# Hybrid attention and mixture-of-experts block: dense stages with 512 moving columns, merged branches turned on TensorE

## The chip, the cores and the metric

The kernel runs on one core of a Trainium2 chip. The metric is the device time of one execution in microseconds (us). Before the change three runs gave a median of 1998.59 us (1990.1 to 1998.81).

## What is computed

One block of a transformer on 256 tokens of width 2048, all in float32:

```python
h = rmsnorm(x, norm1_g)
p = h @ w_in                          # q, k, v of three attentions, gates, 14,888 columns
a = [moba(...), nsa(...), gla(...)]   # three attention branches, each 256 x 1024
merged = sum(sigmoid(gate_b) * (a_b @ w_br_b) for b in range(3))   # gate_b: 2048 columns of p
x = x + merged @ w_out
h2 = rmsnorm(x, norm2_g)
out = final_norm(x + hier_moe(h2, 32 experts, top 2))
```

## The kernel before

Every dense product is done at float32 precision in three passes of TensorE's rounded float32 type. The activations are kept as a high and a low part (`hThi`, `hTlo`: 2048 input rows in 16 blocks of 128 partitions, by 256 tokens). The weights come as **units** of 1 MB: 8 row blocks by 256 columns. For each unit SyncE starts a load into one of three `raw` slots, ScalarE copies it to `whi` (`high_part`), VectorE subtracts (`wlo = raw - whi`, `rest`), and TensorE makes 48 matmuls of 256 moving columns from it (`mm3`, lines 581 to 583: high by high, low by high, high by low). There are 156 units, and semaphores count them: `s_lo` (a unit is split), `s_use` (TensorE is done with it). ScalarE and VectorE split unit u+2 while TensorE works on unit u.

The units belong to five stages, in this order:

- **Feature-major** (`fm`, 40 units): queries and keys, output columns on partitions. The weight block is the stationary operand, `hThi` moves.
- **Token-major** (`tm`, 28 units): values and one gate, tokens on partitions. `hThi` is stationary, the weights move. Between the units lie the GLA decay levels, the NSA compression (`cmp1` to `cmp3`, whose weights go through the same `raw` slots) and the first attention heads.
- **Gates and branches** (`mg`, 72 units): for each branch and each 256 of 2048 columns, two units of gate weights against `hThi` and one unit of branch weights against the branch's output (`ohi`, `olo`). Both are feature-major. ScalarE takes the sigmoid, VectorE multiplies it in and adds the branches up. During the first branch TensorE also does the remaining attention heads (`S`, `T`, `V`: scores, turning, values), one step of a head after each unit.
- **w_out** (`wo`, 16 units): token-major. `add_out` on VectorE adds the residual and scales with the norm's weights; `turn_x2` turns the result on TensorE and `logits` multiplies it with the router's weights.
- **Experts**: 402 MB of weights stream through five slots of SBUF (`bay`) and are used once.

Each engine runs its own list in order. What stands ahead of a waiting instruction on its engine's list therefore delays it, whatever it waits for.

Of the kernel before, what the change touches and what calls it, by code (L numbers as in the profile page):

```python
# [12 lines left out]
P = 128  # L13
T = 256
# [46 lines left out]
TM_COLS = ([C_MV + CW * i for i in range(4)] + [C_GV + CW * i for i in range(4)]  # L61
           + [C_NKV + 3 * CW, C_NKV + 5 * CW] + [C_GG + CW * i for i in range(4)])
N_FM, N_TM = len(FM_COLS), len(TM_COLS)
N_GROUP = N_FM + N_TM
G_LOOP = 15
TM_KS, TM_VW, TM_GG = 8, 9, 10
CMP_AFTER = 10
N_CMPU = 4
U_TM = 2 * N_FM
U_MG = U_TM + 2 * N_TM  # L70
U_WO = U_MG + 9 * N_CG
U_END = U_WO + 2 * N_CG
U_CMP = U_TM + 2 * CMP_AFTER
# [6 lines left out]
def load_of(u):  # L80

    return u + min(max(u - U_CMP, 0), N_CMPU)

# [9 lines left out]
def schedule():  # L93
# [26 lines left out]
    for g in range(N_TM):  # L120
        for half in range(2):
            steps.append(("tm", g, half))
            if 0 <= 2 * (g - CMP_AFTER) + half < N_CMPU:
                steps.append(("cmp1", 2 * (g - CMP_AFTER) + half))
            if g == CMP_AFTER + 2:
# [7 lines left out]
        if g >= TM_GG:  # L133
            steps.append(("gpv", g - TM_GG))
# [4 lines left out]
    for m in range(N_CG):  # L139
        for part in range(3):  # L140
            steps.append(("mg", m, part))

            left = 3 * (N_CG - 1) - (3 * m + part)
            if left <= 0:
                steps.append(("gtr", (0, 1, 3)[-left]))
            attention(MH, UNITS)
            if (m, part) == (N_CG - 4, 0):
                steps.append(("silu",))
            if left == 5:
                steps.append(("gms",))  # L150
            if 1 <= left <= 4:
                steps.append(("gnorm", 4 - left))
            if left == -1:
                steps.append(("gtr", 2))
# [6 lines left out]
def build(nc, x, norm1_g, w_in, cmp_pe, cmp_w1, cmp_w2, gla_wa, gla_ba, gla_norm_g, w_br_moba, w_br_nsa,  # L161
          w_br_gla, w_out, norm2_g, rg_w, rg_b, re_w, re_b, e_gate, e_up, e_down, final_g, out):
    SCHED = schedule()
    with ExitStack() as ctx:
# [47 lines left out]
        TMP0 = TM0 + N_TM * TT * CW  # L212
        whi = r32("whi", AR0, 3 * USIZE)[:, :].rearrange("p (s k n) -> p s k n", s=3, k=UK)
        wlo = r32("wlo", AR0 + 3 * USIZE, 3 * USIZE)[:, :].rearrange("p (s k n) -> p s k n", s=3, k=UK)
        raw = ar(RAW0, 3 * USIZE).rearrange("p (s k n) -> p s k n", s=3, k=UK)
        raw_cmp = ar(RAW0, 3 * USIZE).rearrange("p (s l o) -> p s l o", s=3, l=USIZE // HD)
# [6 lines left out]
        merged_flat = ar(TM0, KT * T)  # L223
# [69 lines left out]
        squares, ss2p = sm(5068, CW), sm(5456, TT * N_CG).rearrange("p (a g) -> p a g", a=TT)  # L293
# [44 lines left out]
        s_sig, s_mrg, s_mhi, s_mlo = sem("s_sig"), sem("s_mrg"), sem("s_mhi"), sem("s_mlo")  # L338
# [33 lines left out]
        def _(sp):  # L372
# [11 lines left out]
            def win_unit(col, half):  # L384
                return win_v[:, UK * half:UK * half + UK, col]

            for u in range(U_CMP + 1):
                g, half = u // 2, u % 2
                col = (FM_COLS + TM_COLS)[g]
                if u >= 3:  # L390
                    sp.wait_ge(s_lo, u - 2)
                load_unit(u % 3, win_unit(slice(col, col + CW), half))
# [5 lines left out]
            for i in range(N_CMPU):  # L398
# [9 lines left out]
                col = (FM_COLS + TM_COLS)[u // 2]  # L408
# [4 lines left out]
                load_unit((p + 1) % 3, win_unit(slice(col, col + CW), u % 2))  # L413
            for u in range(U_CMP + 1 + N_CMPU, U_MG):
                col = (FM_COLS + TM_COLS)[u // 2]
# [4 lines left out]
                load_unit(load_of(u) % 3, win_unit(slice(col, col + CW), u % 2))  # L420

            for bi, branch in enumerate(BRANCH_ORDER):
                with sp.Fori(1, N_CG + 1) as m1:
                    for i in range(3):

                        sp.wait_ge(s_lo, m1 * 3 + (U_MG + 3 * N_CG * bi + i - 5))
                        if i < 2:
                            load_unit((U_MG + N_CMPU + i) % 3,
                                      win_unit(bass.ds(m1 * CW + (C_MG + branch * D - CW), CW), i))
                        else:  # L430
                            load_unit((U_MG + N_CMPU + i) % 3, br_v[branch][:, :, bass.ds(m1 * CW - CW, CW)])
# [11 lines left out]
            for i in range(2 * N_CG):  # L443
                u = U_WO + i
                sp.wait_ge(s_lo, u - 2)
                load_unit(load_of(u) % 3, wout_v[:, UK * (i % 2):UK * (i % 2) + UK, i // 2 * CW:i // 2 * CW + CW])
# [27 lines left out]
            sp.wait_ge(s_hg, N_CG)  # L474
# [84 lines left out]
        def _(pe):  # L559
# [48 lines left out]
            def tm_unit(slot, bank, half, ah, al):  # L608

                for t in range(TT):  # L610
                    for k in range(UK):
                        kk = UK * half + k
                        q = slice(t * P, t * P + P)
                        last = mm3(ps[:, bank, t * CW:t * CW + CW], ah[:, kk, q], al[:, kk, q],
                                   whi[:, slot, k], wlo[:, slot, k],
                                   t == 0 and k == 0 and half == 0, t == 1 and k == UK - 1 and half == 1)
                return last.then_inc(s_use, 1)
# [49 lines left out]
            def values(u):  # L667
# [11 lines left out]
                if kind == "moba":  # L679
                    v = mv[:, :, h * HD:h * HD + HD]  # L680
                    if h == 0:
                        pe.wait_ge(s_ev, N_FM + 4)
                elif kind == "slc":
                    v = kv35[:, :, g * HD:g * HD + HD]
                    mm(o, vc[:, g], cPT[h % 2], start=True, stop=False)
                    if h == 0:
                        pe.wait_ge(s_ev, N_FM + TM_VW + 1)
# [7 lines left out]
            def gla_values(h):  # L695

                if h == 0:
                    pe.wait_ge(s_gA, 9)
                    pe.wait_ge(s_ev, N_FM + 8)
# [23 lines left out]
            def mg_unit(u, slot, s, part, oh, ol):  # L723

                pe.wait_ge(s_lo, u + 1)
                if part < 2:
                    fm_unit(slot, 2 * s, part)
                else:
                    v8 = "p (b t) -> p b t"
                    fm_unit(slot, 2 * s + 1, 0, oh[:, :].rearrange(v8, t=T), ol[:, :].rearrange(v8, t=T), whole=True)  # L730

            for step in SCHED:
# [25 lines left out]
                elif step[0] == "tm":  # L758
                    _, g, half = step
                    G = N_FM + g  # L760
                    pe.wait_ge(s_lo, 2 * G + half + 1)
                    if half == 0:
                        pe.wait_ge(s_ev, G - 2)
                    tm_unit((2 * G + half) % 3, G % 3, half, hThi, hTlo)
                elif step[0] == "cmp1":
# [8 lines left out]
                    pe.wait_ge(s_raw[r % 3], 16 * (r // 3 + 1))  # L774
# [39 lines left out]
                elif step[0] == "mg":  # L814
                    _, m, part = step
                    if part == 0:

                        if m < 2:
                            pe.wait_ge(s_ev, N_GROUP)
                            pe.wait_ge(s_kvc, 1)  # L820
                        else:
                            pe.wait_ge(s_mrg, m - 1)
                    if part == 2 and m == 0:
                        pe.wait_ge(s_olo, 1)
                    mg_unit(U_MG + 3 * m + part, slot_of(U_MG + part), m % 2, part, ohi[0], olo[0])


            for bi in (1, 2):
                def gate_step(m, s):
                    pe.wait_ge(s_mrg, m - 1)  # L830
                    for part in range(3):
                        if part == 2:
                            pe.wait_ge(s_olo, bi + 1)
# [820 lines left out]
```

## Time and profile before

| | us |
|---|---|
| median of three runs | 1998.59 |
| the profiled execution | 1995.22 |
| its span from first to last instruction | 1993.5 |
| dense stages and attention, to the last w_out matmul | 1019 |
| router and experts | 974 |

The profile is of one execution. All sums are made against its own 1995.22 us, 1.7 us more than its span. In rows of the timeline, PE is a matmul, PEld a weight load, SPq the DMA queue of SyncE; the first number is the start in us, the second the duration. Ends of matmuls are modelled, so rates are read from start to start.

### The profile page before, as it was taken

The numbers are of one execution on the slowest core, as the hardware profiler recorded it, in microseconds if no ns is written. First come the engines' busy times: TensorE is split into PE (matmuls) and PEld (weight loads), VectorE is DVE, ScalarE is ACT, GpSimd is POOL, SyncE is SP. The second block draws the span as 40 slices with busy tenths as digits, with TensorE's granted clock in tenths as the row PEclk, the third lists the DMA queues.
The fourth block names the chain that finished last, engine by engine and source line by source line (L and its number), as shares of the span: only waits on it lengthen the run. The fifth ranks groups of instructions, "written<-read, shape, count | busy, mean of one in ns | idle before, by whom it ended". The sixth has DMA issues, their size and how long they took to land.

```text
span 1993.5 us, 27811 instructions
## 1 busy us (share of the span) xinstructions
PE 1647.1 (83%) x12217; PEld 1235.7 (62%) x12217; DVE 607.1 (30%) x774; ACT 500.5 (25%) x608; POOL 9.5 (0%) x42
## 2 busy tenths in 40 slices
PE   7999999989999999999977857667576765857664
PEld 7999999989999999999973314132141411414111
DVE  4444566445555544554430100101000010100102
ACT  5333544345564433444320000000000000000001
POOL 1000000000000000000000000000000000000000
PEclk9999999999999999999988878878788788988778
DMA  7555545464335555656768999999999999999995
GB/s 240 193 192 190 179 159 162 135 191 128 127 121 172 187 189 188 190 187 221 281 283 349 421 421 421 422 421 421 421 421 421 421 421 421 421 421 421 421 421 239
DMA packets 230295, 581.23 MB, mean 292 GB/s; under 512 B 17492, under 2 KB 177704, under 8 KB 180280
## 3 DMA queue, kind: packets, MB, share of 16 engines
q1 hardware_dynamic: 230200, 579.83, 76.4%
q8 instruction: 76, 1.25, 0.3%
q14 instruction: 19, 0.16, 0.0%
HBM read 577.70 MB, written 2.10 MB: 291 GB/s over the span
## 4 chain that ended last, share of the span: by engine, by line
PE 56%; DMA 28%; SPq 12%; DVE 2%; ACT 1%; issue 1%; DVEq 0%; ACTq 0%
DMA at<-in_expert_w_gate_dram 14%; PE ps L581 14%; PE ps L582 14%; PE ps L583 14%; SPq L441 11%; DMA at<-in_expert_w_up_dram 7%; DMA at<-in_expert_w_down_dram 6%; PE ps L930 5%; PE ps L913 2%; PE ps L951 2%; PE ps L715 1%; DMA at<-in_w_in_dram 1%; PE ps L691 1%; PE ps L647 0%; DVE wlo L1289 0%
## 5 line engine op out<-in xcount | busy, mean ns | idle before, releaser
L930 PE MATMUL ps<-at,at 128*32 128x512 f32 x2048 | 326.9, 798 | 222.6 <-DMA at<-in_expert_w_up_dram 115.7
L1289 DVE TENSOR_TENSOR wlo<-at,whi 128x2048 fp32r<-128x2048 f32 x156 | 357.1, 2292 | 308.5 <-ACT whi L1018 308.5
L581 PE MATMUL ps<-hThi,whi 128*128 128x256 f32 x1408 | 391.4, 278 | 1.5 <-DVE wlo L1289 1.5
L582 PE MATMUL ps<-hTlo,whi 128*128 128x256 f32 x1408 | 389.6, 277 | 0.0
L583 PE MATMUL ps<-hThi,wlo 128*128 128x256 f32 x1408 | 389.5, 277 | 0.0
L930 PEld LDWEIGHTS ps<-at,at 128*32 128x32 f32 x2048 | 76.3, 141 | 471.1 <-issue 200.3
L1018 ACT ACTIVATE whi<-at 128x2048 fp32r<-128x2048 f32 x156 | 298.2, 1915 | 259.1 <-PE ps L583 209.2
L581 PEld LDWEIGHTS ps<-hThi,whi 128*128 128x128 f32 x1408 | 264.5, 188 | 2.1 <-DVE wlo L1289 1.7
L583 PEld LDWEIGHTS ps<-hThi,wlo 128*128 128x128 f32 x1408 | 264.7, 188 | 0.0
L582 PEld LDWEIGHTS ps<-hTlo,whi 128*128 128x128 f32 x1408 | 264.6, 188 | 0.0
L951 PE MATMUL ps<-at,at 128*32 128x512 f32 x1024 | 141.2, 707 | 73.7 <-DMA at<-in_expert_w_down_dram 70.2
L1592 DVE TENSOR_TENSOR at<-at,ps 128x512 f32<-128x512 f32 x8 | 5.5, 688 | 543.4 <-PE ps L930 543.4
L951 PEld LDWEIGHTS ps<-at,at 128*32 128x32 f32 x1024 | 35.8, 127 | 173.7 <-issue 88.3
L1212 ACT ACTIVATE at<-ps 128x512 f32<-128x512 f32 x8 | 4.8, 597 | 492.5 <-PE ps L930 492.5
L581 PE MATMUL ps<-whi,hThi 128*128 128x256 f32 x448 | 127.3, 284 | 0.0
L582 PE MATMUL ps<-wlo,hThi 128*128 128x256 f32 x448 | 125.4, 280 | 0.0
L583 PE MATMUL ps<-whi,hTlo 128*128 128x256 f32 x448 | 125.2, 279 | 0.0
L913 PEld LDWEIGHTS ps<-at,at 128*128 128x128 f32 x512 | 112.4, 311 | 9.3 <-issue 9.3
L913 PE MATMUL ps<-at,at 128*128 128x128 f32 x512 | 113.9, 385 | 3.0 <-issue 3.0
L1603 DVE TENSOR_TENSOR at<-at,ps 128x512 f32<-128x512 f32 x64 | 44.0, 688 | 224.4 <-PE ps L970 224.4
L581 PEld LDWEIGHTS ps<-whi,hThi 128*128 128x128 f32 x448 | 84.4, 188 | 0.1
L582 PEld LDWEIGHTS ps<-wlo,hThi 128*128 128x128 f32 x448 | 84.3, 188 | 0.1
(270 smaller groups left out, 1848.9 us busy)
## 6 DMA issues: line engine op xcount, KB each, us to landing
at<-in_expert_w_gate_dram SPq DMA_DIRECT2D x128, 1024.0 KB, 27.2
at<-in_expert_w_up_dram SPq DMA_DIRECT2D x128, 1024.0 KB, 26.0
at<-in_expert_w_down_dram SPq DMA_DIRECT2D x128, 1024.0 KB, 26.8
at<-in_w_in_dram SPq DMA_DIRECT2D x116, 1024.0 KB, 5.1
at<-in_w_out_dram SPq DMA_DIRECT2D x16, 1024.0 KB, 7.9
at<-in_w_br_moba_dram SPq DMA_DIRECT2D x8, 1024.0 KB, 5.3
at<-in_w_br_gla_dram SPq DMA_DIRECT2D x8, 1024.0 KB, 5.2
at<-in_w_br_nsa_dram SPq DMA_DIRECT2D x8, 1024.0 KB, 5.3
```

The source lines that it names most:

```text
L441: sp.dma_start(bay[slot][:, e], src).then_inc(s_land[slot], 16)
L581: mm(o, ah, bh, start=start, stop=False)
L582: mm(o, ah, bl, start=False, stop=False)
L583: return mm(o, al, bh, start=False, stop=stop)
L691: mm(o, v[:, 0], pt[:, 0:T], start=kind == "moba", stop=False)
L715: last = mm(ps[:, 4 + t, h * P:h * P + P], g[:, h, t * P:t * P + P], g[:, h, t * P:t * P + P], start=True, stop=True)
L913: last = mm(o, h2[:, t, :].rearrange("p (c k) -> p k c", k=KT)[:, k], Gb[:, t], start=t == 0, stop=t == TT - 1)
L930: last = mm(ps[SLOTS * e:SLOTS * e + SLOTS, i % 2, :], xgT[:, k, SLOTS * e:SLOTS * e + SLOTS], w[:, e, j * FF:j * FF + FF], start=k == 0, ...
L951: last = mm(ps[SLOTS * e:SLOTS * e + SLOTS, 2 + c, :], hmid[:, j, SLOTS * e:SLOTS * e + SLOTS], w[:, e, c * W:c * W + W], start=j == 0, st ...
L1018: A(whi[:, slot], raw[:, rslot], ACT.Copy).then_inc(s_hi, 1)
L1289: v.tensor_tensor(wlo[:, slot], raw[:, rslot], whi[:, slot].bitcast(F32), ALU.subtract).then_inc(s_lo, 1)
L1603: v.tensor_tensor(xc, xc, ps[:, 6 + t, :], ALU.add).then_inc(s_add, 1)
```

## The change

The token-major, gate, branch and w_out stages get units of 4 row blocks by 512 columns, still 1 MB. `UT` is 4, `N_WG` is 4 (groups of 512 columns). A matmul of these stages moves 512 columns of weights, the stationary operand is a block of 128 rows by 128 tokens, and each 512-column result of 128 tokens fills one PSUM bank. A unit is 24 matmuls. Gates and branches become token-major too, so `merged` is token-major, and `turn_merged` turns it with 32 transposes on TensorE (8 for each 512 columns) before w_out. ScalarE and VectorE then split `merged` from PSUM. The `fm` stage and the experts are unchanged. A new semaphore `s_t0` tells when the first 128 tokens of a group are done.

```diff
-            def tm_unit(slot, bank, half, ah, al):
+            def tm_unit(slot, banks, k0, ah, al, first, final):
                 for t in range(TT):
-                    for k in range(UK):
-                        kk = UK * half + k
+                    for k in range(UT):
                         q = slice(t * P, t * P + P)
-                        last = mm3(ps[:, bank, t * CW:t * CW + CW], ah[:, kk, q], al[:, kk, q],
-                                   whi[:, slot, k], wlo[:, slot, k],
+                        last = mm3(ps[:, banks[t], :], ah[:, k0 + k, q], al[:, k0 + k, q], whi4[:, slot, k], wlo4[:, slot, k],
...
-                if part < 2:
-                    fm_unit(slot, 2 * s, part)
+                if i < 4:
+                    tm_unit(u % 3, (0, 1), UT * i, hThi, hTlo, i == 0, i == 3)
                 else:
-                    fm_unit(slot, 2 * s + 1, 0, oh[:, :].rearrange(v8, t=T), ol[:, :].rearrange(v8, t=T), whole=True)
+                    tm_unit(u % 3, (2, 3), UT * (i - 4), oh8[bi], ol8[bi], i == 4, i == 5)
...
+            def turn_merged(c):
+                pe.wait_ge(s_mrg, TT * (2 * N_WG + c + 1))
...
+                for b in range(2):
+                    for k in (2 * b, 2 * b + 1):
+                        for t in range(TT):
+                            last = nc.tensor.transpose(ps[:, 4 + b, (k % 2) * T + t * P:(k % 2) * T + t * P + P],
+                                                       merged[:, c, t, k * P:k * P + P], ident)
+                    last.then_inc(s_mT, 1)
...
+            for cg in range(N_WG, 3 * N_WG):
+                for i in range(COL_UNITS):
+                    mg_unit(cg, i)
+                    if i == 1 and cg > 2 * N_WG:
+                        turn_merged(cg - 2 * N_WG - 1)
...
-            for g in range(N_CG):
-                for half in range(2):
-                    if 2 * g + half + 2 < 2 * N_CG:
-                        rest_at(U_WO + 2 * g + half + 2)
+            for g in range(N_WG):
+                for qd in range(4):
+                    u = U_WO + 4 * g + qd + 2
+                    if u < U_END:
+                        rest_at(u)
+                    if g == 0 and qd == 0:
+                        merged_low(N_WG - 1)
                 if g == 0:
                     dve.wait_ge(s_xr, 16 * TT)
                 add_out(g)
```

TensorE's list where the second branch's product begins (rows are output, moving operand, stationary operand, and the stationary and moving columns). Before:

```order
L581 MATMUL ps<-hThi,whi 128x256
L582 MATMUL ps<-hTlo,whi 128x256
L583 MATMUL ps<-hThi,wlo 128x256
L725 REGISTER_ALU
L581 MATMUL ps<-ohi_b,whi 128x256
L582 MATMUL ps<-olo_b,whi 128x256
L583 MATMUL ps<-ohi_b,wlo 128x256
```

After:

```order
L601 MATMUL ps<-whi,hThi 128x512
L602 MATMUL ps<-wlo,hThi 128x512
L603 MATMUL ps<-whi,hTlo 128x512
L601 MATMUL ps<-whi,ohi_b 128x512
L602 MATMUL ps<-wlo,ohi_b 128x512
L603 MATMUL ps<-whi,olo_b 128x512
```

The weights have become the moving operand, and each matmul moves twice the columns with one weight load, as before.

VectorE's list at the start of w_out (line 1289 and 1344 split a unit, 1476 and 1403 make the low part of `merged`, 1483 and 1489 or 1555 and 1560 are `add_out`). Before:

```order
L1476 TENSOR_TENSOR merged_lo<-at_4096_62,merged_hi 128x512
L1463 REGISTER_ALU
L1463 COMPARE_AND_BRANCH
L1289 TENSOR_TENSOR wlo<-at_6144_56,whi 128x2048 x2
L1483 TENSOR_TENSOR at_4096_50<-at_4096_50,ps 128x2x256
L1489 TENSOR_TENSOR at_4096_51<-at_4096_50,at_2048_139 128x2x256
L1289 TENSOR_TENSOR wlo<-at_6144_56,whi 128x2048 x2
```

After:

```order
L1344 TENSOR_TENSOR wlo<-at_6144_56,whi 128x2048
L1403 TENSOR_TENSOR merged_lo<-ps,merged_hi 128x512 x2
L1344 TENSOR_TENSOR wlo<-at_6144_56,whi 128x2048 x3
L1555 TENSOR_TENSOR at_4096_50<-at_4096_50,ps 128x512
L1560 TENSOR_TENSOR at_4096_51<-at_4096_50,at_2048_139 128x512
L1555 TENSOR_TENSOR at_4096_50<-at_4096_50,ps 128x512
L1560 TENSOR_TENSOR at_4096_51<-at_4096_50,at_2048_139 128x512
```

The first `add_out` stood behind the splits of w_out's units 2 and 3 (counted from 0); now it stands behind those of units 2 to 5.

## Rows read from the trace of the kernel before

**Rows 1.** The page: span, busy times, TensorE's clock and bandwidth in 40 slices.

```profile
span 1993.5 us, 27811 instructions
PE 1647.1 (83%) x12217; PEld 1235.7 (62%) x12217; DVE 607.1 (30%) x774; ACT 500.5 (25%) x608; POOL 9.5 (0%) x42
PEclk9999999999999999999988878878788788988778
GB/s 240 193 192 190 179 159 162 135 191 128 127 121 172 187 189 188 190 187 221 281 283 349 421 421 421 422 421 421 421 421 421 421 421 421 421 421 421 421 421 239
```

**Rows 2.** Groups of instructions: busy us, mean ns, idle before and its releaser.

```profile
L581 PE MATMUL ps<-hThi,whi 128*128 128x256 f32 x1408 | 391.4, 278 | 1.5 <-DVE wlo L1289 1.5
L1289 DVE TENSOR_TENSOR wlo<-at,whi 128x2048 fp32r<-128x2048 f32 x156 | 357.1, 2292 | 308.5 <-ACT whi L1018 308.5
L1018 ACT ACTIVATE whi<-at 128x2048 fp32r<-128x2048 f32 x156 | 298.2, 1915 | 259.1 <-PE ps L583 209.2 <-DMA at<-in_w_in_dram 31.9 <-DMA at<-in_w_out_dram 18.1
```

**Rows 3.** Timeline of TensorE: where runs of dense matmuls begin and end.

```profile
262.37 0.28 PE L582 MATMUL ps<-wlo,hThi 128*128 128x256 f32 x1
...
273.44 0.28 PE L583 MATMUL ps<-whi,hTlo 128*128 128x256 f32 x1
...
491.02 0.28 PE L582 MATMUL ps<-hTlo,whi 128*128 128x256 f32 x1
...
496.43 0.28 PE L583 MATMUL ps<-hThi,wlo 128*128 128x256 f32 x1
...
662.28 0.29 PE L581 MATMUL ps<-hThi,whi 128*128 128x256 f32 x1
...
673.18 0.28 PE L581 MATMUL ps<-ohi_b,whi 128*128 128x256 f32 x1
...
678.92 0.29 PE L581 MATMUL ps<-hThi,whi 128*128 128x256 f32 x1
...
962.11 0.28 PE L582 MATMUL ps<-wlo,merged_hi 128*128 128x256 f32 x1
...
973.38 0.28 PE L583 MATMUL ps<-whi,merged_lo 128*128 128x256 f32 x1
```

**Rows 4.** Timeline: weight loads ahead of 15-column matmuls; plain float32 matmuls of 256 columns.

```profile
482.14 0.30 PEld L653 LDWEIGHTS ps<-at,at 128*128 128x128 f32 x2
...
483.04 0.19 PEld L581 LDWEIGHTS ps<-hThi,whi 128*128 128x128 f32 x1
...
372.52 0.59 PE L691 MATMUL ps<-at,at 128*128 128x256 f32 x2
...
372.95 0.38 PE L692 MATMUL ps<-at,at 128*128 128x128 f32 x2
```

**Rows 5.** Chain of work at the start of w_out, in order of time.

```profile
912.08 0.34 SPq L451
...
921.51 7.60 SPq L463
...
941.00 2.29 DVE wlo L1289
...
943.93 0.70 DVE at L1489
...
944.67 0.90 PE ps L851 x4
```

**Rows 6.** Stretches: length, busy PE, PEld, DVE, ACT, POOL (x), clock, DMA.

```profile
382.00:446.00 64.00, 57.37 (x518) 53.83 (x517) 24.21 (x44) 23.45 (x47) 0.00 (x0) 0.95 0.54 168
440.00:640.00 200.00, 199.22 (x1610) 192.77 (x1609) 109.09 (x216) 108.19 (x187) 0.00 (x0) 1.00 0.44 141
...
944.60:951.60 7.00, 6.92 (x34) 6.93 (x35) 4.51 (x3) 2.67 (x4) 0.00 (x0) 0.52 1.03 376
```

**Rows 7.** Timeline in the first branch: VectorE's last step of a head; TensorE turning it.

```profile
486.81 0.38 DVE L1419 SCALAR_TENSOR_TENSOR at<-at,at,at 128x15 f32<-128x15 f32 x2
...
489.25 0.49 PE L661 MATMUL ps<-at,at 128*128 128x128 f32 x3
```

More of the change, by code:

```diff
@@ L82, in load_of, with raw_landed @@
     return u + min(max(u - U_CMP, 0), N_CMPU)
+def raw_landed(n):
+    return 16 * (n // 3 + 1) + sum(16 for k in range(U_TM + 4 * TM_KV, U_TM + 4 * TM_KV + 4) if k <= n and k % 3 == n % 3)
 UNITS = MH + 2 * NH
@@ L119, in schedule @@
     steps.append(("diag",))
-    for g in range(N_TM):
+    for g in range(2 * N_TM):
         for half in range(2):
[L122 to L125, printed above, removed]
+            steps.append(("tm", 2 * g + half))
+            if 0 <= 2 * (g - STEP_CMP) + half < N_CMPU:
+                steps.append(("cmp1", 2 * (g - STEP_CMP) + half))
+            if g == STEP_CMP + 2:
                 steps.append(("cmp2", "cmp3")[half:half + 1])
@@ L132, in schedule @@
             steps.append(("flat",))
-        if g >= TM_GG:
-            steps.append(("gpv", g - TM_GG))
+        if g >= STEP_GG:
+            steps.append(("gpv", g - STEP_GG))
     while count[0] < MH + 2:
@@ L138, in schedule @@
     count[0] = MH
[L139 to L154, printed above, removed]
+    n_step = N_WG * COL_UNITS
+    for i in range(n_step):
+        steps.append(("mg", i))
+        left = n_step - 3 - i
+        if left <= 0:
+            steps.append(("gtr", (0, 1, 3)[-left]))
+        attention(MH, UNITS)
+        if i == n_step - 12:
+            steps.append(("silu",))
+        if left == 5:
+            steps.append(("gms",))
+        if 1 <= left <= 4:
+            steps.append(("gnorm", 4 - left))
+        if left == -1:
+            steps.append(("gtr", 2))
     assert count[0] >= UNITS + 2
@@ L758, in _ @@
                 elif step[0] == "tm":
[L759 to L764, printed above, removed]
+                    tm_proj(step[1])
                 elif step[0] == "cmp1":
@@ L884, in _ @@
-            logits(N_CG - 2)
-            turn_x2(N_CG - 1)
-            logits(N_CG - 1)
+                for b in range(2):
+                    pe.wait_ge(s_h2A, 2 * g + b + 1)
+                    for t in range(TT):
+                        for k in (4 * g + 2 * b, 4 * g + 2 * b + 1):
+                            last = mm(ps[:, 6 + t, 0:36], h2T[:, k, t * P:t * P + P], rw[:, k, :],
+                                      start=k == 0, stop=k == KT - 1)
+                if g == N_WG - 1:
+                    last.then_inc(s_lgt, 1)
@@ L888, in _ @@
+            turn_x2(N_WG - 1)
+            logits(N_WG - 1)
             pe.wait_ge(s_rc, 5)
@@ L1146, in _ @@
[L1146 to L1162 removed]
+                elif step[0] == "mg" and step[1] % COL_UNITS == 3:
+                    sigmoids(step[1] // COL_UNITS)
@@ L1492, in _ @@
-            for g in range(N_CG):
-                for half in range(2):
-                    if 2 * g + half + 2 < 2 * N_CG:
-                        rest_at(U_WO + 2 * g + half + 2)
+                elif step[0] == "mg" and step[1] % COL_UNITS == 5:
+                    merge(step[1] // COL_UNITS)
+            for cg in range(N_WG, 3 * N_WG):
+                for i in range(COL_UNITS):
+                    rest_at(U_MG + COL_UNITS * cg + i + 2)
+                    if i == 2 and cg > 2 * N_WG:
+                        merged_low(cg - 2 * N_WG - 1)
+                    if i == 5:
+                        merge(cg)
@@ L1496, in _ @@
+            for g in range(N_WG):
+                for qd in range(4):
+                    u = U_WO + 4 * g + qd + 2
+                    if u < U_END:
+                        rest_at(u)
+                    if g == 0 and qd == 0:
+                        merged_low(N_WG - 1)
                 if g == 0:
```

380 lines of the change are left out of this document (206 added, 174 removed).

## Prediction

> **What bounds the kernel now.** I read the page first. Its bandwidth row stands at 421 GB/s from slice 23 of 40 to the last but one, and near 190 before [rows 1]. So the kernel has two halves: the experts, at one rate of DMA throughout, and the dense stages, in which DMA is not at that rate. The change touches the second kind only. What it saves there starts the experts' stream earlier and should come off the end in full.
>
> In the groups of instructions I looked at who waits in the dense stages. The 1408 matmuls of line 581 that move `hThi` waited 1.5 us in all; VectorE's splits waited 308.5 us for ScalarE's, and those 209.2 us for TensorE [rows 2]. So TensorE sets the pace, and the other two wait for it. Then I read TensorE's pace from the timeline, from start to start [rows 3]. In the token-major stage 94 steps from 262.37 to 273.44 give 117.8 ns for one matmul. The gates of branches two and three take 10.90 us for 96, or 113.5 ns; a branch product 5.74 us for 48, 119.6 ns; w_out 11.27 us for 94, 119.9 ns. A gate unit behind an attention step took 5.41 us for 46, 117.6 ns; in the timeline 10 of the first branch's 16 gate units run at this pace, the other 6 at the pace of 113.5.
>
> What sets 113 to 120 ns? 256 columns at one per cycle of 2.4 GHz would be 106.7 ns, and the clock was granted in full (1.00) here [rows 6]. The other candidate is the weight load, one for each matmul. Where the matmuls have only 15 columns, eight loads took from 482.14 to 483.04, 112 ns each [rows 4]. So loads of 128 by 128 can follow each other every 112 ns at best, and the dense matmuls run within 1 to 8 ns of that. I read it so: the load, not the stream, sets the pace. A matmul with 512 cycles of stream exists in the trace as plain float32 of 256 columns, at 0.84 ns or two cycles a column: two of line 691 took from 372.52 to 372.95, 215 ns each [rows 4], with the same kind of weight load hidden in them.
>
> **The change part by part.**
>
> *The matmuls.* Two of 256 columns (227 to 240 ns together) become one of 512. Its bounds: 215 ns, the plain float32 row, is the lower end. The upper end is that the excess over the stream is a fixed cost of each matmul: 213.3 + 11.1 = 224.4 ns where `hThi` is stationary, as it is today in the token-major run, and 213.3 + 13.3 = 226.6 for branches and w_out. I take 218, nearer to the row with the same stream and load, with 3 ns for a stream that reads its operand at twice that row's rate. A unit is then 24 x 218 = 5.23 us. It was 48 x 117.8 = 5.65 us (token-major, 28 units, and 10 gate units), 48 x 113.5 = 5.45 (38 gate units), 5.74 (24 branch units) and 5.76 (16 in w_out). The gains are 28 x 0.42 = 11.8 us, 10 x 0.42 = 4.2, 38 x 0.22 = 8.2, 24 x 0.51 = 12.2 and, for 11 of the 16 units of w_out (the first five are below), 11 x 0.53 = 5.8. Together 42.2 us.
>
> The Trainium skill, in "TensorE: Matmul & The Clock Gate", section "Back-to-back issue gap", puts the isolated warm gap at N/2.4 + 2.5 ns. That would be 109.2 ns for 256 columns and 215.8 for 512, so the change would save only 2.6 ns in two matmuls, 7 us in all. The rows of today (113.5 to 119.9 ns) disagree with its first figure; with its second alone, against today's rows, the sum would gain another 6 us. Neither is used below.
>
> *The transposes.* 32 of 128 by 128; each costs at most the 112 ns of its weight load. 24 lie in the third branch's gates: 2.7 us on TensorE's path. The other 8 lie ahead of the wait described next and cost nothing. They wait for no one: `turn_merged` comes two units (10.5 us) after the column group whose last sum it needs, and that sum is two operations of VectorE, as long as `add_out`'s 0.70 us [rows 5].
>
> *ScalarE and VectorE.* They make the same operations on as many columns. Their splits (1.9 and 2.3 us a unit [rows 2]) lie beside 5.2 us of TensorE instead of 5.4 to 5.8. In the first branch, with attention, each is busy 109 of 200 us [rows 6]. The tightest place that I found there: VectorE finishes a head at 487.19 (486.81 + 0.38), and TensorE wants it at 489.25 [rows 7]. A unit shorter by 0.4 us leaves 1.6 us of these 2.1. I cost it at nothing; its price, if the cover goes, is a rival below.
>
> *DMA.* A unit of 1 MB every 5.2 us is some 200 GB/s, less than half of the experts' 421. Rows of 2 KB instead of 1 KB can only shorten a landing that nothing waits for, so nothing is counted.
>
> *The NSA compression.* Between 382 and 446 us TensorE was busy 57.4 of 64 us [rows 6]: loads there wait for the compression's matmuls. Four units that lie in it may only make these waits longer: minus 4 x 0.42 = 1.7 us.
>
> *The start of w_out.* Here a wait grows. SyncE starts the residual's load at 912.08, when the last branch unit is done, then issues the router's weights (7.60 us for one DMA from 921.51), and behind them the load of w_out's unit 5. VectorE splits that unit from 941.00 to 943.29, then does the second `add_out`, and TensorE, which had run out of work, goes on at 944.67: 32.6 us after 912.08 [rows 5]. Behind it the clock was at 0.52 for 7 us [rows 6], so nearly all of that at the lower of its two levels. After the change TensorE reaches the same place earlier, after five units and 8 transposes (27 us), but SyncE's list is the same, so the split again ends 31.2 us in. And `add_out(0)`, which `turn_x2(0)` needs, now stands behind it with four operations of 0.7 us: 34.0 us. So the first five units gain nothing, and the wait ends 1.4 us later than today: minus 1.4. The slow clock behind it I take as equal, with nothing in the rows that tells it apart for a longer stop.
>
> *Sum.* 42.2 - 2.7 - 1.7 - 1.4 = 36.4 us. Against the profiled 1995.2 us: **1959 us**. The median of the runs lies 3.4 us higher, within what runs differ by.
>
> **The rivals.**
>
> *The excess is a fixed cost of every matmul* (224.4 and 226.6 ns). Units then take 5.39 and 5.44 us: 28 x 0.27 + 10 x 0.27 + 38 x 0.06 + 24 x 0.30 + 11 x 0.32 = 23 us, less 6: 1978 us. For it: the excess differs with the operands (113.5, 117.8, 119.6), which a pure load bound doesn't explain. Against: the plain float32 row shows only 2 ns.
>
> *The excess belongs to the columns* (a stream of this type slowed by a sixteenth to an eighth whenever a weight stream runs beside it). This is the one on the other side. 512 columns take 235.6 ns with `hThi` stationary and 240 otherwise. Token-major, branches and w_out gain nothing; 38 gate units, which go from 113.5 to the token-major pace, lose 0.21 us each, 7.8 us; with 2.7 and 1.4 more that is 12 us: 2007 us. One us of gain goes for each 0.375 ns of interval (111 units of 24), so from 218 + 36.4 x 0.375 = 231.6 ns on the change is slower. Against it: in plain float32 the stream of 512 cycles has 2 ns of excess, not 27.
>
> *Attention becomes the bound in the first branch.* If VectorE's and ScalarE's chain between scores and turning (2.1 us of slack) takes up what TensorE gains there, the gain of its 24 units is lost: 10 x 0.42 + 6 x 0.22 + 8 x 0.51 = 9.6 us, 1968 us. For it: both engines go through their lists in order, and two sigmoids now wait for one unit. Against: there are four such places instead of eight, and 1.6 us of slack stay.
>
> *Nothing that can be measured.* An excess between the two rivals above (an interval of 228 to 235 ns) leaves a change of less than 10 us. For it: today's excess is not explained to the last ns. Against: the plain float32 row again. The Trainium skill's two figures, from the page and section above, would taken together end here too: 7 us of gain less 6 us; today's rows exclude the first of them.
>
> **How the numbers follow.** Chances: the forecast (215 to 220 ns) 0.53; the fixed cost 0.22; attention 0.10; no change 0.08; per column 0.05; anything better than 215 ns, such as a shorter stop at the compression, 0.02. At 215 ns the sum is 8 us better (111 x 24 x 3 ns): 1951; runs differ by 4 us or so, so the low end is 1945. The high end takes in the fixed cost with the median's 3.4 us and a little more: 1985. That leaves out about 0.15. Faster by more than 0.5% (10 us, about what a measurement of this kernel can tell from no change): 0.87; within: 0.08; slower: 0.05.
>
> **What would show it.** In the profile after: dense matmuls of 512 columns from start to start at 215 to 220 ns, at one pace whatever is stationary; weight loads busy for about half as long in these stages; the last w_out matmul 36 us earlier than 1019; TensorE idle about 7 us at the start of w_out, with its releaser VectorE's `add_out`; bandwidth in the experts unchanged. Wrong would be: intervals of 224 or more, gaps ahead of line 661's successor in the first branch, or an expert stage that starts earlier and ends no earlier.

## The result, and the profile after

The changed kernel takes 1985.98 us (median of 19 runs) where the kernel before takes 1996.14 (19 runs): a ratio of 0.9948, 95% interval 0.9935 to 0.9961. It is faster by about 10 us, and not by the 36 forecast; the time lies 1 us above the range. The profiled execution has a span of 1980.3 us, 13.2 less than that of before.

The page of the changed kernel: span, TensorE, its clock and the bandwidth in 40 slices, and the group that answers to line 581's in [rows 2].

```profile
span 1980.3 us, 22024 instructions
PE 1635.4 (83%) x9465; PEld 1107.9 (56%) x9465; DVE 604.1 (31%) x774; ACT 493.5 (25%) x588; POOL 9.5 (0%) x42
PEclk9999999999999999999988979888797887978887
GB/s 238 192 199 190 172 170 159 139 191 130 126 128 170 191 191 192 191 191 252 243 297 397 421 421 420 421 421 421 421 421 420 421 421 421 421 421 421 421 421 229
...
L601 PE MATMUL ps<-whi,hThi 128*128 128x512 f32 x608 | 241.5, 397 | 0.0
```

Against [rows 1] there are 2752 matmuls fewer, the bandwidth of the experts is the same 421 GB/s, and the slice ahead of it stands at 397 instead of 349. TensorE still waits for no one in these units (0.0 us of idle time ahead of line 601). So the work is as it was meant, and the question is the pace. The timeline of TensorE in the changed kernel (start, length of one, line, tiles), where runs begin and end, as in [rows 3] (a run's last row can be the first matmul of the next run): token-major, a branch product with the gates behind it, w_out, and the last of all:

```profile
276.34 0.40 PE L603 MATMUL ps<-whi,hTlo 128*128 128x512 f32 x1
...
286.65 0.39 PE L603 MATMUL ps<-whi,hTlo 128*128 128x512 f32 x1
...
660.32 0.39 PE L601 MATMUL ps<-whi,ohi_b 128*128 128x512 f32 x1
...
671.21 0.39 PE L601 MATMUL ps<-whi,hThi 128*128 128x512 f32 x1
...
693.19 0.39 PE L601 MATMUL ps<-whi,ohi_b 128*128 128x512 f32 x1
...
910.48 0.40 PE L602 MATMUL ps<-wlo,merged_hi 128*128 128x512 f32 x1
...
931.79 0.39 PE L603 MATMUL ps<-whi,merged_lo 128*128 128x512 f32 x1
...
1004.70 0.39 PE L603 MATMUL ps<-whi,merged_lo 128*128 128x512 f32 x1
```

Token-major: 45 steps in 10.31 us, 229.1 ns each. Branches: 48 in 10.89 us, 226.9. Gates: 96 in 21.98 us, 229.0. w_out: 94 in 21.31 us, 226.7. The forecast had 218 for all of them. Two gates' matmuls of 256 columns took 227.0 ns in branches two and three, so there the wider matmul is slower than what it replaces.

Where the time went is best seen from the starts of the stages (us from the span's start; the later kernels are those of the experiments below):

| | before | after | halves | early add_out (its second run) | aligned |
|---|---|---|---|---|---|
| start of the token-major stage | 249.08 | 250.22 | 249.80 | 249.32 | 250.15 |
| it and the first branch take | 396.06 | 388.03 | 396.52 | 388.06 | 386.59 |
| branches two and three take | 266.74 | 265.67 | 271.96 | 265.68 | 263.99 |
| w_out, first to last matmul | 107.13 | 100.78 | 102.05 | 95.87 | 96.00 |
| all that follows | 974.5 | 975.6 | 975.5 | 975.8 | 975.6 |

The last row changes by 1.3 us at most: what the dense stages save does come off the end, to within that. The change won 8.0 us in the second row, 1.1 in the third, 6.4 in w_out, and lost 1.1 ahead of the first token-major unit, in code that it does not touch: the last feature-major units ran at 117.8 ns in this execution and at 113.5 in that of before (both paces occur with the same code, see the end).

The start of w_out in the changed kernel, from the chain of work, and the stretch behind it (columns as in [rows 6]):

```profile
904.12 0.34 SPq L471
...
909.03 11.43 SPq L483
...
922.28 5.90 DMA at<-in_w_out_dram
...
932.37 0.69 DVE at L1555
...
934.47 0.70 DVE at L1560
935.22 1.91 PE ps L897 x8
...
936.00:943.00 7.00, 7.00 (x29) 5.86 (x28) 3.56 (x2) 1.96 (x3) 0.00 (x0) 0.80 1.02 415
```

The wait ends, as forecast, with the second operation of `add_out(0)`, but 31.1 us after 904.12 and not 34.0 us, and the clock behind it is at 0.80 for 7 us, part at 1.2 and part at 2.4 GHz, not at 0.52 as before [rows 6]. (Counted from the restart itself, as the row of before is, it is 0.76. In the chain the first four matmuls of the next unit take 0.43 us each, the later ones 0.23.) TensorE stood idle for 3.0 us, not 7, and the last matmul of w_out came 14.3 us earlier than 1019, not 36.

### The profile page after: what moved, and what is told of

Read it like the earlier page. It is cut to its first block, busy times and chain, and to the rows that moved or that the text cites. A ratio compares the mean times of both kernels' runs of the same rounds, so it can differ in the third digit from the quotient of the medians.

```text
span 1980.3 us, 22024 instructions
## 1 busy us (share of the span) xinstructions
PE 1635.4 (83%) x9465; PEld 1107.9 (56%) x9465; DVE 604.1 (31%) x774; ACT 493.5 (25%) x588; POOL 9.5 (0%) x42
## 4 chain that ended last, share of the span: by engine, by line
PE 55%; DMA 33%; SPq 8%; DVE 2%; ACT 1%; issue 1%; DVEq 0%; ACTq 0%
DMA at<-in_expert_w_up_dram 20%; PE ps L601 14%; PE ps L603 14%; PE ps L602 14%; DMA at<-in_expert_w_down_dram 12%; SPq L461 7%; PE ps L980 5%; PE ps L1001 2%; PE ps L963 1%; PE ps L735 1%; PE ps L1020 1%; SPq L483 1%; PE ps L711 1%; DMA at<-in_w_in_dram 1%; PE ps L667 1%
## 5 line engine op out<-in xcount | busy, mean ns | idle before, releaser
L980 PE MATMUL ps<-at,at 128*32 128x512 f32 x2048 | 322.6, 789 | 225.6 <-DMA at<-in_expert_w_up_dram 117.5
L601 PE MATMUL ps<-whi,hThi 128*128 128x512 f32 x608 | 241.5, 397 | 0.0
L602 PE MATMUL ps<-wlo,hThi 128*128 128x512 f32 x608 | 238.2, 392 | 0.0
L603 PE MATMUL ps<-whi,hTlo 128*128 128x512 f32 x608 | 238.1, 392 | 0.0
L601 PE MATMUL ps<-hThi,whi 128*128 128x256 f32 x640 | 177.7, 278 | 1.0 <-DVE wlo L1344 1.0
L602 PE MATMUL ps<-hTlo,whi 128*128 128x256 f32 x640 | 177.3, 277 | 0.0
L603 PE MATMUL ps<-hThi,wlo 128*128 128x256 f32 x640 | 177.3, 277 | 0.0
L603 PEld LDWEIGHTS ps<-whi,hTlo 128*128 128x128 f32 x608 | 114.2, 188 | 25.1
L601 PEld LDWEIGHTS ps<-hThi,whi 128*128 128x128 f32 x640 | 120.3, 188 | 1.8 <-DVE wlo L1344 1.2
L603 PEld LDWEIGHTS ps<-hThi,wlo 128*128 128x128 f32 x640 | 120.5, 188 | 0.0
L602 PEld LDWEIGHTS ps<-hTlo,whi 128*128 128x128 f32 x640 | 120.1, 188 | 0.0
```

What stands on the lines that cost most here:

```text
L601: mm(o, ah, bh, start=start, stop=False)
L602: mm(o, ah, bl, start=False, stop=False)
L603: return mm(o, al, bh, start=False, stop=stop)
L980: last = mm(ps[SLOTS * e:SLOTS * e + SLOTS, i % 2, :], xgT[:, k, SLOTS * e:SLOTS * e + SLOTS], w[:, e, j * FF:j * FF + FF], start=k == 0, ...
```

## The experiments

Each starts from the changed kernel.

**Widths and weights.** 672 extra matmuls stand ahead of the first token-major unit, in blocks; their sums are overwritten by that unit. In the trace they are 768 records, since each of the 96 in plain float32 leaves two. The rounded float32 type of all the others is called fp32r from here on.

```diff
+                for i in range(4):
+                    three(W)
+                for i in range(2):
+                    three(384)
...
+                for i in range(2):
+                    three(W, 64)
...
+                for i in range(48):
+                    mm(ps[:, banks[0], :], hThi[:, 0, 0:P], whi4[:, slot, 0], start=i == 0, stop=i == 47)
```

> The changed kernel with 744 extra matmuls ahead of its first token-major unit, read from the trace one block at a time: 512 columns four times over (24 matmuls each, same operands and order as the real units), then 384, 256, 128 columns, then 512 columns with a stationary of 64 and of 32 columns, 512 columns alternating between two PSUM banks, the same pair of operands over and over, both operands from one tile, the feature-major form, low parts only, and plain float32 of 256 and 128 columns. Their sums are overwritten by the real units. In the real units the interval from start to start is 229.1 ns with hThi stationary and 226.7 with the branch outputs or merged stationary, 13 to 16 ns over the stream's 213.3. Theory 1, a fixed excess of each fp32r matmul: 384 columns take 173 to 176 ns, 256 take 118 to 120, and neither a smaller stationary nor idle neighbours nor another bank changes the excess. Theory 2, an excess per column: 384 take 170 to 172 and 256 take 113 to 115. Theory 3, the weight load that runs beside the stream: with 64 and 32 columns stationary the 512-column interval falls by half of the excess or more, to 222 and below. Theory 4, traffic of ScalarE, VectorE and DMA: the fourth of the first four repeats, with these idle, is at 215 to 218. Theory 5, accumulating into one bank back to back: alternating banks gives 215 to 218. Plain float32 of 256 columns: 215 to 219 in a long run as in the pairs.

The timeline of TensorE with the first and last matmul of blocks: 72 of 512 columns, 48 of 384, 48 of 256, 48 of 512 with 64 columns stationary; then two blocks as one row each (start, length of the whole row): the same operands over and over, and half of the block of plain float32 of 256 columns. The last row is a stretch, with columns as in [rows 6].

```profile
255.25 0.39 PE L751 MATMUL ps<-whi,hThi 128*128 128x512 f32 x1
...
271.50 0.39 PE L753 MATMUL ps<-whi,hTlo 128*128 128x512 f32 x1
271.73 0.34 PE L751 MATMUL ps<-whi,hThi 128*128 128x384 f32 x1
...
279.88 0.34 PE L753 MATMUL ps<-whi,hTlo 128*128 128x384 f32 x1
280.05 0.28 PE L751 MATMUL ps<-whi,hThi 128*128 128x256 f32 x1
...
285.59 0.28 PE L753 MATMUL ps<-whi,hTlo 128*128 128x256 f32 x1
...
291.01 0.39 PE L751 MATMUL ps<-whi,hThi 128*64 128x512 f32 x1
...
301.75 0.40 PE L753 MATMUL ps<-whi,hTlo 128*64 128x512 f32 x1
...
324.10 11.15 PE L781 MATMUL ps<-whi,hThi 128*128 128x512 f32 x48
...
362.62 10.52 PE L794 MATMUL ps<-hThi 128*128 128x256 f32 x48
...
260.70:271.70 11.00, 11.00 (x49) 9.02 (x49) 0.00 (x0) 0.00 (x0) 0.00 (x0) 1.00 0.08 28
```

512 columns: 16.25 us for 71 steps, 228.9 ns. In the last 11 us of them VectorE and ScalarE did nothing and DMA was at 0.08, as the stretch below shows; theory 4 falls. 64 columns stationary: 228.5 ns, and 32 gave 231.7; theory 3 falls. Two banks in turn gave 228.9, so theory 5 falls, and the same operands each time (11.15 us less one matmul's 0.39, over 47) again 228.9. 384 columns took 173.4 ns and 256 took 117.9: excesses of 15.6, 13.4 and 11.2 ns over the streams. That is theory 1 with a smaller part that grows with the columns; theory 2, from 229 down in proportion, would have had 171.8 and 114.5. A record of plain float32 of 256 columns takes 215.8 ns by the starts of all 96 in a long run too: the row that the forecast stood on was sound, but for its own type, and for one of the two records that such a matmul leaves.

**Halves.** Each 512-column matmul becomes two of 256, with all else as changed.

```diff
-                        last = mm3(ps[:, banks[t], :], ah[:, k0 + k, q], al[:, k0 + k, q], whi4[:, slot, k], wlo4[:, slot, k],
+                            c = slice(h * T, h * T + T)
+                            last = mm3(ps[:, banks[t], c], ah[:, k0 + k, q], al[:, k0 + k, q], whi4[:, slot, k, c], wlo4[:, slot, k, c],
```

> The changed kernel with each 512-column matmul split into two of 256 columns, everything else (token-major layout, units, turns, queues) as changed. Theory 1 (a fixed excess of each matmul): token-major, gate, branch and w_out pairs go back to 235.6 ns (hThi stationary) and 240 ns (branch outputs and merged), so 76 units lose 24 x 6.5 ns and 40 lose 24 x 13.3 ns: 11.9 + 12.8 = 24.7 us slower than the changed kernel, about 2010 us, and slower than the kernel before by 12 to 15 us, which is what the new layout costs without the wider matmul (gates at the slower pace, and the turns). Theory 2 (excess per column): no difference from the changed kernel, 1986.

1998.9 us, a ratio of 1.0038 to the kernel before (1.0022 to 1.0054). The new layout without the wider matmul is slower than the old one, and the wider matmul is worth 0.9%, some 18 us, in it; theory 2 (no difference) falls. Theory 1 asked for 24.7. The timeline of TensorE in its second branch (a column group's gates, its branch product, the next group's gates) shows one reason:

```profile
680.53 0.28 PE L601 MATMUL ps<-whi,hThi 128*128 128x256 f32 x1
...
702.29 0.28 PE L601 MATMUL ps<-whi,ohi_b 128*128 128x256 f32 x1
...
713.81 0.28 PE L601 MATMUL ps<-whi,hThi 128*128 128x256 f32 x1
```

192 gate matmuls take 21.76 us, 113.3 ns each and not 117.8: two of them are faster than one of 512 columns. In this trace 18 of the 48 gate units run so, the others at 117.8; that is 3.9 us of what is missing from 24.7. Branch products take 120.0 (11.52 us for 96). The other reason is w_out, which lost 1.3 us instead of 5.1, since TensorE reached its wait later and stood for 1 us instead of 3.

**The early `add_out`.** One move on VectorE.

```diff
+                    if g == 0 and qd == 3:
+                        dve.wait_ge(s_xr, 16 * TT)
+                        add_out(0)
                     if u < U_END:
                         rest_at(u)
...
-                if g == 0:
-                    dve.wait_ge(s_xr, 16 * TT)
-                add_out(g)
+                if g > 0:
+                    add_out(g)
```

> The changed kernel with one move on VectorE: the first add_out stands ahead of the split of w_out's unit 5 instead of behind it. In the changed kernel TensorE stops from 931.0 to 935.2, then runs 4 us at a lower clock; the split ends at 932.4, the first add_out at 935.2. Theory: the order on VectorE sets 2.8 us of the stop, and the slow clock behind it goes with it: 3 to 4 us faster, about 1982. Rival: TensorE gains it, but the experts' stream is set by when their loads can start, and the end does not move: 1986.

1978.49 us, 0.9927 (0.9901 to 0.9952); a second run of the same kernel, below, gave 0.9917 (0.9895 to 0.9939). VectorE and TensorE at this place, from the timelines, and the stretch behind it:

```profile
926.20 0.68 DVE L1555 TENSOR_TENSOR at<-at,ps 128x512 f32<-128x512 f32 x1
...
928.69 0.69 DVE L1560 TENSOR_TENSOR at<-at,at 128x512 f32<-128x512 f32 x1
...
933.22 1.04 PE L897 MATMUL ps<-at,at 128*128 128x128 f32 x8
934.01 0.48 PE L601 MATMUL ps<-whi,merged_hi 128*128 128x512 f32 x1
...
936.00:943.00 7.00, 7.00 (x33) 5.79 (x32) 3.92 (x3) 4.17 (x4) 0.00 (x0) 1.00 1.03 420
```

`add_out(0)` now runs while VectorE would have waited for a landing, and TensorE goes from unit to turns to unit without any idle time. The clock stays at 1.00. w_out takes 95.87 us, 4.9 less. All four profiles with the early `add_out` have w_out at 95.87 to 96.00 us; the six of 512-column kernels with the late one lie between 97.85 and 102.17. The ratios of the whole kernel say 4 to 6 us, with intervals that overlap the changed kernel's. So moving one operation in VectorE's list was enough to take the whole stop away. The rival (the experts' stream holds the end) falls.

**And the router's weights on GpSimd's queue.**

```diff
+            pool.wait_ge(s_use, U_WO - 2 * COL_UNITS)
+            for k in range(0, KT, 4):
+                pool.dma_start(rw[:, k:k + 4, GROUPS:36], re_w[0].rearrange("(k p) n -> p k n", p=P)[:, k:k + 4]).then_inc(s_rw, 16)
...
-                    sp.dma_start(rw[:, :, GROUPS:36], re_w[0].rearrange("(k p) n -> p k n", p=P)).then_inc(s_rw, 16)
```

> As the run before, and the router's weights go by GpSimd's queue from 12 units ahead of w_out instead of by SyncE's between w_out's units 4 and 5. In the changed kernel one of these loads holds SyncE for 11.43 us, and the load of unit 5 is issued at 922.28 instead of some 15 us earlier. Theory: the whole stop goes (4.2 us, and about 1.4 us of lower clock): 5 to 6 us faster than the changed kernel, about 1980. Rivals: the end does not move because the experts' stream sets it (1986); or the 128-byte packets slow the loads of the third branch and a stop arises there (slower than 1986).

1978.17 us, 0.9921 (0.9901 to 0.9941): no different from the run before it. w_out again takes 95.87 us. The 11.43 us for which SyncE is held no longer hold anyone once `add_out(0)` is early. No run moves the router's weights alone, so whether that would have been enough as well stays open.

**Pairs of operands.** Why is the pace 228.9 with `hThi` stationary, and 226.7 with the others?

```diff
+                run(hf, wh)
+                run(lf, wh)
+                run(wh, wh)
...
+                run(wh, hf)
```

> The changed kernel with 14 blocks of 24 extra matmuls of 512 columns ahead of its first token-major unit, each block with another pair of tiles as stationary and moving operand (hThi, hTlo, whi, wlo). So far the interval was 228.9 ns with hThi or hTlo stationary and whi or wlo moving, and 226.7 with whi stationary and moving; with branch outputs or merged stationary it is 226.7 too. Theory A, the place of the stationary decides (hThi and hTlo lie in the low part of the slab, the others in the high part): 228.9 in every block with hThi or hTlo stationary, 226.7 in the others. Theory B, the place of the moving operand decides together with it (both in one part 226.7, or two parts 228.9): hThi stationary with hThi moving gives 226.7, whi stationary with hThi moving 228.9. Theory C, the order of the two and neither place: all blocks between these values without such a rule, as the starting phase falls.

Four of its 14 blocks, one row each (moving tile, then stationary):

```profile
255.66 5.66 PE L750 MATMUL ps<-whi,hTlo 128*128 128x512 f32 x24
...
282.99 5.60 PE L750 MATMUL ps<-wlo,whi 128*128 128x512 f32 x24
288.43 5.76 PE L750 MATMUL ps<-hThi,whi 128*128 128x512 f32 x24
...
304.94 5.60 PE L750 MATMUL ps<-hTlo,hThi 128*128 128x512 f32 x24
```

Both operands from `hThi` and `hTlo`, or both from the weights: 5.60 us, 226.7 ns by the starts. `hTlo` or `hThi` stationary with weights moving: 228.9. The reverse: 233.3. Past their first steps all seven blocks with both operands from one part were at 226.7, and none of the seven from two parts: B in kind, with 233.3 where it said 228.9 for weights stationary. A falls, since `hThi` stationary takes either value.

**The slab in another order.**

```diff
-        XS0, HB0 = 0, TT * D
+        AR0 = 0
+        XS0 = AR0 + 40960
+        HB0 = XS0 + TT * D
...
-        AR0 = SM0 + 5840
```

> The changed kernel with the slab's parts in another order: the region of the weight units first, then the residual, hThi and hTlo behind it; no instruction changes. Theory A or B above (the places of the operands decide between 228.9 and 226.7 ns): the 76 units with hThi stationary change their interval, by A to 226.7, 76 x 24 x 2.2 ns = 4 us faster, or branches and w_out go to 228.9, 40 x 24 x 2.2 ns = 2 us slower. Theory C: intervals and time as in the changed kernel, 0.995 of the kernel before.

1988.35 us, 0.9967 (0.9949 to 0.9985). Units of 512 columns ran at 226.7 ns, those with `hThi` too (227 to 228 behind an attention step, until the pace settles), though `hThi` and the weights still lie far apart: B fails as put. And the feature-major units went to 120.0 ns, so that the token-major stage began at 261.34. In this order both tiles begin at multiples of 512 bytes from each other; before, the weights began 64 bytes past a multiple of 256. That made theory D.

**Alignment.** One operand starts some words (of 4 bytes) further on.

```diff
+                for off in (0, 4, 8, 16, 32, 48, 64, 80, 96, 112):
+                    run(hf, 0, T, wf, off, W, W)
+                for off in (0, 4, 8, 16, 32, 48, 64, 80, 96, 112):
+                    run(wf, off, T, hf, 0, T, T)
```

> The changed kernel with 28 blocks of 24 extra fp32r matmuls ahead of the first token-major unit: one operand starts 0, 4, 8, 16, 32, 48, 64, 80, 96 and 112 words further on in the weight tile. In the changed kernel the weight tiles begin 320 bytes past a multiple of 512 bytes from the place where hThi begins; with the slab in the other order, where both begin at such a multiple, hThi stationary took 226.7 ns instead of 228.9, and the feature-major units 120 instead of 113.4. Theory D, the alignment of the two operands to each other decides: 512 columns moving at 48 words (the multiple of 512 bytes) take 226.7, at 0 words 228.9, and the others form a pattern that repeats with some power of two; feature-major 256 columns take 120 at 48 words and 113 to 118 at 0. Theory A again, the region decides and alignment does nothing: every block of a form takes the same, 228.9 or 113 to 118.

Blocks of 24 with `hThi` stationary and the weights moving, at 32, 48, 64 and 112 words, and feature-major ones at 0 and 48 words:

```profile
271.49 5.76 PE L749 MATMUL ps<-whi,hThi 128*128 128x512 f32 x24
...
277.09 5.62 PE L749 MATMUL ps<-whi,hThi 128*128 128x512 f32 x24
...
282.55 5.67 PE L749 MATMUL ps<-whi,hThi 128*128 128x512 f32 x24
...
299.25 5.62 PE L749 MATMUL ps<-whi,hThi 128*128 128x512 f32 x24
...
304.71 2.99 PE L749 MATMUL ps<-hThi,whi 128*128 128x256 f32 x24
...
318.88 3.03 PE L749 MATMUL ps<-hThi,whi 128*128 128x256 f32 x24
```

By the starts behind the first steps, 512 columns take 226.7 ns at 48 and 112 words, 228.6 at 0 and 64, 233 to 234 at 16, 32 and 96, 232.4 at 80, and 231.0 and 233.6 at 4 and 8. It repeats every 64 words, 256 bytes. Moving the stationary's start instead, or taking both operands from one weight tile, gives the same values (within 2 ns) for the same distance modulo 256 bytes. 256 columns take 120.0 at 48 and 112, and 117.5 to 118.9 elsewhere. Theory D holds, A falls.

**192 bytes of padding.** The same with no other move of the slab.

```diff
-        AR0 = SM0 + 5840
+        AR0 = SM0 + 5840 + 48
```

> The changed kernel with 192 bytes left free ahead of the weight region, so that hThi and the weight tiles begin at multiples of 512 bytes from each other; regions keep their order and no instruction changes. Theory D (alignment): feature-major units at 120 ns instead of 113.4 to 117.8, token-major and gate units at 226.7 instead of 228.9, branches and w_out as they were: 12 us lost in the feature-major stage, 4 us won behind it, 8 us slower than the changed kernel, about 1990. Theory A (the region): no interval changes, 1980 to 1986.

1990.44 us in a single run. A feature-major block and a column group's gates, first and last:

```profile
210.38 0.28 PE L602 MATMUL ps<-hTlo,whi 128*128 128x256 f32 x1
...
221.66 0.28 PE L603 MATMUL ps<-hThi,wlo 128*128 128x256 f32 x1
...
678.87 0.39 PE L601 MATMUL ps<-whi,hThi 128*128 128x512 f32 x1
...
700.63 0.39 PE L601 MATMUL ps<-whi,ohi_b 128*128 128x512 f32 x1
```

11.28 us for 94 steps, 120.0 ns; 21.76 for 96, 226.7. The token-major stage began at 261.26, 11.0 us later than in the changed kernel, and from there to w_out it won 4.9 us. Both intervals are as D said.

**Aligned where it pays.** The early `add_out`, and the token-major units' weights 48 words further on in slots 64 words longer; what lies behind is moved along by a multiple that keeps its distance right.

```diff
+        SW = USIZE + 64
+        RAW0 = 6 * SW + 48
...
+        whi4 = whi_s[:, :, 48:48 + USIZE].rearrange("p s (k n) -> p s k n", k=UT)
+        wlo4 = wlo_s[:, :, 48:48 + USIZE].rearrange("p s (k n) -> p s k n", k=UT)
```

> The changed kernel with the early add_out, and the weight tiles of the token-major units placed 192 bytes further on than those of the feature-major units, so that hThi and the weights that move past it begin at multiples of 256 bytes from each other; branch outputs and merged keep such a distance, and the feature-major units keep theirs. Theory D (alignment modulo 256 bytes): feature-major units stay at 113.4 to 117.8 ns, all 116 units of 512 columns run at 226.7; 76 x 24 x 2.2 ns = 4 us faster than the kernel with the early add_out alone, and 8 us faster than the changed kernel. Rival: intervals as expected, but an attention step or the compression in the first branch takes the gain up: 2 us or less.

> The kernel with the early add_out once more, on the same chip as the aligned one and beside the same runs of the kernel before: 0.9927 of the kernel before, as in its first run, 4 us slower than the aligned one by theory D, equal by its rival.

1973.51 us, 0.9887 (0.9869 to 0.9904), against 1977.43 and 0.9917 (0.9895 to 0.9939) for the early `add_out` alone: 3.9 us by the medians where 4 were expected, though the two intervals overlap. By the table the stages with `hThi` won 3.2 us, 1.7 of them in branches two and three, where 1.7 follow from 2.2 ns a matmul. Gates of the aligned kernel:

```profile
669.51 0.39 PE L604 MATMUL ps<-whi,hThi 128*128 128x512 f32 x1
...
691.27 0.39 PE L604 MATMUL ps<-whi,ohi_b 128*128 128x512 f32 x1
```

21.76 us for 96 steps, 226.7 ns. This kernel beats the one before by 22 us beside the same runs of it, and the changed one by 0.6% (0.9887 to 0.9948).

## Why the prediction was wrong

**The failed step is the price of a matmul of 512 columns**, 218 ns, "nearer to the row with the same stream and load". It measured 229.0 with `hThi` stationary and 226.8 with the branch outputs and merged. With the measured intervals in the prediction's own sum, the gains are 28 x 24 x 6.5 ns = 4.4 us (token-major), 10 x 24 x 6.2 = 1.5 and 38 x 24 x -2.0 = -1.8 (gates), 24 x 24 x 12.3 = 7.1 (branches) and 11 x 24 x 13.1 = 3.5 (w_out): 14.7 us instead of 42.2. With the other terms as forecast that leaves 8.9 us in place of 36.4; the medians differ by 10.2, the two profiled executions by 13.2. So this term alone missed by 27.5 us; the smaller ones, taken together, missed by some 4 us the other way.

The step behind it was the reading that the weight load sets the pace of 256 columns, so that a longer stream would hide it. Narrow matmuls do keep one pace (128 columns took 111.7 ns, the 112 of [rows 4]), but a stationary of half or a quarter of the columns left 512 columns where they were. The trace of before already had a row against the reading: 48 matmuls of 256 columns with only 40 columns stationary (the second and the last):

```profile
19.82 0.28 PE L582 MATMUL ps<-hTlo,wsm_hi 128*40 128x256 f32 x1
...
25.23 0.28 PE L583 MATMUL ps<-hThi,wsm_lo 128*40 128x256 f32 x1
```

46 steps in 5.41 us, 117.6 ns, the pace of a full stationary. Nor were the loads busy for half as long afterwards: from 660 to 900 us 1065 of them were busy for 197.8 us (186 ns each), where before 2078 had filled all 240 us (115 ns each). Their recorded time grows with the stream beside them, so it doesn't measure what a load costs.

The excess is a cost of each fp32r matmul: 13.3 ns at 256 columns (120.0) and at 512 (226.7) when the operands are aligned to each other. Every matmul here has a load of its own, so no run separates a cost of the matmul from a fixed cost of the change of weights. It was the rival "a fixed cost of every matmul" that came true, and its price for branches and w_out, 226.6, is what was measured. For `hThi` it was wrong too (224.4): today's lower paces there, 113.5 and 117.8, were no smaller fixed cost but an effect of alignment, which is a gain at 256 columns and a loss of 2.2 ns at 512. That is why the gates of branches two and three, forecast to win 7.0 us, lost time. It is also why the change fell short of that rival's 1978 us (1982.07 in the profiled execution).

The Trainium skill, in "TensorE: Matmul & The Clock Gate", section "Back-to-back issue gap", puts the isolated warm gap at N/2.4 + 2.5 ns, by estimate 215.8 ns for 512 columns. The records of plain float32 agree (215.8 by their starts), if each streams 512 cycles as the forecast read them; the fp32r rows, at 226.7 to 233.6, do not, and the measurement decides.

**Turns.** Forecast 2.7 us; eight of them, from 813.62, put the next unit's start off to 814.41, and its first step takes 0.31 us instead of 0.23: 0.87 us, three times, 2.6. Right.

**Compression.** Forecast -1.7 us. The token-major stage and the first branch won 8.0 us, where the intervals alone give 7.6: 4.4 for the token-major units, 1.2 and -0.4 for eight gate units at either pace, and 8 x 24 x 12.3 ns = 2.4. (Of the ten gate units at 117.8 ns that the forecast put into the first branch, two open the second; its sum is the same.) So nothing was lost on balance.

**The start of w_out.** Forecast -1.4 us. The releaser was named rightly, `add_out` behind the split of unit 5, and with `add_out` early the stop is gone. The sign was wrong: the wait ended 1.5 us sooner than before, counted from the end of the branches, and less of the slow clock followed. What failed is the split of unit 5, which ended 28.2 us in and not 31.2. The four operations behind it took 2.8 us as forecast. Before, that unit's load had taken 8.25 us to land:

```profile
930.78 8.25 DMA at<-in_w_out_dram
```

Now it took 5.90, and 5.8 to 6.3 in every profile with the new rows of 2 KB and the router's weights ahead of it. The forecast had counted nothing for the longer rows, as for a landing that nothing waits for; this one is waited for. No run changes the rows alone, so that they are the reason is not shown. w_out won 6.4 us where 4.4 were forecast.

**Attention, ScalarE, VectorE and DMA** at nothing: right but for that load. TensorE's idle time ahead of the units is 0.0 us, and between 440 and 640 us TensorE was busy 199.22 us before and after. **The experts** start earlier by what is saved and end so: right to 1.1 us (974.5 and 975.6).

## What to carry to other kernels

Take the price of a matmul from rows of its own type: a stream as long in another type has another fixed cost. Widening the moving operand saves one fixed cost for each pair, 13 ns here, and nothing of the stream; where today's pace is already below that (113.5 ns for 256 columns) it can lose. When a wait has several candidates, look first whether the engine's own list holds ready work behind work that waits, since moving one such operation gave some 5 us here, and freeing a held DMA queue gave nothing on top. When a reading says what sets a pace, look for a row in which that thing is smaller: the one with 40 stationary columns stood in the trace before any run.

## What the runs showed of the hardware

The pace of fp32r matmuls depends on the distance between the start of the moving and of the stationary operand, modulo 256 bytes. Moving less stationary at 0 gives 226.7 ns for 512 columns, 64 bytes 228.6 to 229.1, 128 bytes 231.8 to 233.6, 192 bytes 233.1 to 233.5; and 120.0 for 256 columns at 0 against 117.8 at 192. Away from 0, 256 columns have a second pace of 113.3 to 113.5 that whole stretches keep: the same feature-major units had 113.5 in the profile of before and 117.8 in that of after, and the gates in halves kept 113.3 through most of the second branch and 117.8 through most of the third. What picks one of the two stays open; it is worth 1 us in the last feature-major units alone.
